# Pausing the weight prefetch at the start, a copy of the norm's broadcast, and a new placing of background work in an eight-core two-layer decoder step

## The chip, the cores and the metric

The kernel runs on the eight cores of one Trainium2 chip. Every core runs the same program on its own prompt sequence (2048 tokens) and its own 16 sample sequences (128 tokens), with the same weights. The metric is the device time in microseconds of the slowest core. A profile is of one execution; its trace is that of the slowest core.

## The reference

```
for l in 0, 1:
    sh1, sc1, g1, sh2, sc2, g2 = silu(c) @ w_ada[l] + b_ada[l]     # modulation, per sequence
    h = rmsnorm(x, norm_mix[l]) * (1 + sc1) + sh1
    l = 0:  a, xin, b, c = h @ w_in0;  mix = [pooling(a), b * conv3(c * xin)] @ w_out0
    l = 1:  u, v = gelu(h @ w_uv1);    mix = (u * (tril(W_s) rmsnorm(v) + b_s)) @ w_out1
    x = x + g1 * mix
    h = rmsnorm(x, norm_ffn[l]) * (1 + sc2) + sh2
    ga, va = split(conv3(h @ ffn_up[l]));  x = x + g2 * ((gelu(ga) * va) @ ffn_down[l])
y = rmsnorm(x, norm_final)
```

The width is 1024, the inner width of the channel mixer 2816. Besides y the last rows of the pooling and convolution inputs are returned.

## The kernel before

Everything is kept feature-major: 128 features on the partitions, tokens along the free dimension, eight such blocks k (or m) for the width. The 2048 prompt tokens are two streams of 1024: A (with the 128 sample tokens behind it, 1152 columns, tiles `xa`, `ha`) and B (`xb`, `hb`). A token tile ti is 512 columns (ti 0 and 1), ti 2 is the samples. The program is a fixed order of operations; semaphores follow from what each reads and writes. The stages alternate: mixer0(A), mixer0(B), ffn(A), ffn(B), mixer1(A), mixer1(B), ffn(A), ffn(B). In the trace these begin at about 95, 208, 332, 617, 864, 977, 1089 and 1375 us.

Each engine executes its own queue in order. PSUM holds three pairs of 512 columns (`pp`, given out in turn by `newpair`), one bank `pS` for sample work and one bank `pN` for modulation, sums and the norm's broadcast.

Weights: `WStream` (lines 295 to 356) knows the order of all uses. It has NS_W slots of 128x2048 bf16 (`wsl`). `free` marks a slot, the next `tick` issues the next transfers of that order into all free slots, on POOL's queue, since the transfer casts f32 to bf16. Loads of x and state and all stores go through SP's queue.

A norm (`g_stats`, `g_norm`, `g_apply`, lines 486 to 536): ScalarE squares x into h (`sq_main`), TensorE sums them by matmuls against ones into `pN`, the DVE and POOL make x^-0.5 of it (`rstd_pow`, tile `rs`), TensorE spreads the result of one token tile over all partitions with a matmul against the identity, again into `pN` (`bcast`, two blocks of instructions in the trace for each matmul since it is f32), and the DVE multiplies x by scale and by `pN` (tile `bg`), ScalarE adds the shift and writes h. For ti 2 three DVE operations do it. The final norm (`g_fin_apply`) writes staging slots in `ha` instead and stores them.

Norms of the other stream and modulation pieces (`g_ada`: two weights, 32 small matmuls) are generators, fed into a stage as background: `bg_stage` takes an early list (one piece per call at once) and a later list that runs once the stage is armed (`bg_arm`). At each `pump()` so many pieces are taken that all are done at the last but one call (line 436). `bg_end` empties what is left.

ffn (lines 998 to 1126) goes over 22 steps j. Step j: up-projection of c = 1 (`up(j, 1)`), background, perhaps one unit of a down-projection from the queue Q, then `up(j, 0)`. For each, ScalarE evacuates PSUM into E and scales into Y, the DVE adds the two other taps of the convolution (`tap`), ScalarE applies gelu, and the DVE writes the product (`mult`) into a slot of R. A down unit (`Unit`) has 2x2 accumulation groups of 512 columns and two `residual` updates. The down-projection runs in thirds of 8, 7 and 7 slots; each third gives four units. So units stand in steps 1 to 4 (from the mixer before), 9 to 12 and 16 to 19; the last third goes to the next stage. In the last ffn it is done at the end, by token tile (lines 1095 to 1126), with the final norm behind it. The start (`program`, from line 1151) loads x, computes four modulation pairs, and norms stream A.

Of the kernel before, what the change touches and what calls it, by code (L numbers as in the profile page):

```python
# [16 lines left out]
EPS = 1e-6  # L17
NS_W = 8
# [134 lines left out]
def build_program():  # L153
# [50 lines left out]
    bg_t = sb("bg", [128, 4, 512])  # L204
    wsl = [sb(f"wsl{i}", [128, 2048], BF16) for i in range(NS_W)]
    tms_t = sb("tms", [128, 2, 16, 8])
    par_t = sb("par_t", [128, NPAR])
    ct_t = sb("ct_t", [128, 8, 17])
# [45 lines left out]
    def slotK(s, c0=0, n=1184):  # L254
        return RK(s * RW * 2 + c0 * 2, n * 2)

    def Rslot(s, c0, n):
        return R_t[:, s * RW + c0: s * RW + c0 + n]
# [36 lines left out]
    class WStream:  # L295
# [4 lines left out]
        def reset(self):  # L300
            self.i = 0
            self.issued = 0
            self.busy = [None] * NS_W
            self.slot_of = {}
            self.later = []

# [18 lines left out]
        def tick(self):  # L325
# [6 lines left out]
            while self.issued < len(self.specs) and None in self.busy:  # L332
# [94 lines left out]
    def pump():  # L427
# [8 lines left out]
        target = -(-n * BG["c"] // max(1, c - 1))  # L436
# [48 lines left out]

    def g_apply(st, ti, which):
        sh, sc = (0, 8) if which == 0 else (24, 32)
        off = ti * 512
        if ti < 2:
            for k0 in range(0, 10, 2):  # L490
                if k0 < 8:
                    for k in (k0, k0 + 1):
                        stt(bg_t[:, k % 4, :], st.x[:, k, off:off + 512], modp(sc + k), pN[:, 0:512], ALU.mult, ALU.mult,
                            xK(st, k, ti) + [NK, ("mod", sc + k)], [("bg", k % 4)])
# [6 lines left out]
        else:  # L501
            tt(bgs_v, st.x[:, :, 1024:1152], pN[:, 0:128].unsqueeze(1).to_broadcast([128, 8, 128]), ALU.mult,
               [("x", 0, k, 2) for k in range(8)] + [NK], bgk01)
# [8 lines left out]
    def g_stats(st):  # L512
        for ti in range(2):
# [7 lines left out]
        for ti in range(3 if st.samp else 2):  # L521
            sums(st, ti)
# [4 lines left out]
        yield  # L527

    def g_norm(st, which):
        yield from g_stats(st)  # L530
        for ti in range(3 if st.samp else 2):
            bcast(ti)
            yield
            yield
# [5 lines left out]

    fst = {"n": 0}
    stg_a = ha_t[:, :, :].rearrange("p k n -> p (k n)").bitcast(F32)

    def stage_slot(n=1):
        i = fst["n"]
        if i + n > 9:
# [8 lines left out]
    def g_fin_apply(st, ti):  # L555
        off = ti * 512
        if ti < 2:
            for k in range(8):
                o, ks = stage_slot()
                stt(o, st.x[:, k, off:off + 512], par(P_NFIN + k), pN[:, 0:512], ALU.mult, ALU.mult,  # L560
                    xK(st, k, ti) + [NK, "par"], ks)
                store(yp_d[:, k, st.i * 1024 + off: st.i * 1024 + off + 512], o, ks[:1])
                if k % 2:
                    yield
        else:
            o, ks = stage_slot(2)
            o3 = o.rearrange("p (k n) -> p k n", n=128)
# [757 lines left out]
```

How the kernel before makes its waits and increments, by code:

```python
            def body(e, ops=ops, eng=eng):  # L134
                for op in ops:
                    for y in op.need:
                        if y.dma:
                            e.wait_ge(lane_sems[(y.eng, y.lane)], 16 * (y.gen + 1))
                        else:
                            e.wait_ge(sems[y.eng], y.val)
                    ins = op.fn(e)
                    if op.dma:
                        ins.then_inc(lane_sems[(eng, op.lane)], 16)
                    elif op.sig:
                        ins.then_inc(sems[eng], 1)
```

## Time and profile before

| | us |
|---|---|
| median of 3 runs | 1673.34 (1672.23 to 1675.02) |
| the profiled execution | 1670.87 |
| its span, slowest core | 1669.2 (all cores 1661.5 to 1669.2) |

```profile
PE 1452.5 (87%) x9238; PEld 756.7 (45%) x9238; DVE 1024.3 (61%) x1010; ACT 789.7 (47%) x955; POOL 275.4 (16%) x676
PE   1146998699799999999998898989899999998976
PEclk9987999799999999999999999999999999999988
```

PE is TensorE's matmul, PEld its weight load, ACT ScalarE, DVE VectorE, POOL GpSimd. The digits are tenths of busy time in 40 slices of the span, PEclk the granted TensorE clock.

### The profile page before, as it was taken

Reading aid. Unit: us, or ns where it says so; the run is one execution under the profiler, and the core shown is the slowest. Engines: PE = TensorE matmul, PEld = TensorE weight load, DVE = VectorE, ACT = ScalarE, POOL = GpSimd, SP = SyncE. Lnnn points to the kernel's source line nnn. Section 1 sums busy time; section 2 is a strip of 40 time slices with the busy share of each in tenths; the row PEclk is TensorE's granted clock in tenths of the full one; section 3 lists DMA queues with packets and bytes.
Section 4 is the critical chain, followed back from the end, with each engine's and each line's share of the span. In section 5 each row is a group of like instructions: output and inputs, shape, how many; then the busy total and the mean of one; then the engine's idle time right before and its main releaser. Section 6 shows DMA issues by size and latency. Waiting matters only on the chain.

```text
span 1669.2 us, 26305 instructions; the slowest of 8 cores (1661.5 to 1669.2 us)
## 1 busy us (share of the span) xinstructions
PE 1452.5 (87%) x9238; PEld 756.7 (45%) x9238; DVE 1024.3 (61%) x1010; ACT 789.7 (47%) x955; POOL 275.4 (16%) x676
## 2 busy tenths in 40 slices
PE   1146998699799999999998898989899999998976
PEld 0123444255454555444455566544454544444433
DVE  0153463656668867667864533566658777677775
ACT  1243314444737554655653523535636464745342
POOL 2000121111011112221222110111111111222110
PEclk9987999799999999999999999999999999999988
DMA  9941764468444567744543452535444444445522
GB/s 177 237 98 22 129 112 84 78 121 151 78 84 90 93 126 124 124 66 70 88 71 64 91 90 39 89 70 96 83 86 86 89 83 80 71 76 109 103 54 101
DMA packets 73317, 157.95 MB, mean 95 GB/s; under 512 B 8546, under 2 KB 34658, under 8 KB 73188
## 3 DMA queue, kind: packets, MB, share of 16 engines
q0 software_dynamic: 33984, 120.34, 43.0%
q1 hardware_dynamic: 39204, 35.93, 7.7%
q8 instruction: 75, 1.23, 0.3%
q14 instruction: 54, 0.44, 0.1%
HBM read 258.71 MB, written 17.85 MB: 166 GB/s over the span
## 4 chain that ended last, share of the span: by engine, by line
PE 68%; ACT 10%; DVE 8%; issue 6%; SPq 4%; DMA 3%; POOL 0%; DVEq 0%; ACTq 0%; POOLq 0%
PE pp L367 61%; PE pS L367 4%; SPq L399 4%; ACT Y L383 4%; DVE Y L386 4%; PE pN L367 3%; ACT E L383 3%; ACT hb L383 2%; ACT ha L383 2%; DVE bg L386 1%; DMA E<-stf 1%; DVE R L390 1%; DMA xa<-xp 1%; DMA R<-stp 1%; DVE ha L386 1%
## 5 line engine op out<-in xcount | busy, mean ns | idle before, releaser
L386 DVE SCALAR_TENSOR_TENSOR Y<-E,par_t,Y 128x1184 f32<-128x1184 f32 (+1 forms) x368 | 501.6, 1366 | 322.3 <-ACT Y L383 309.7
L367 PE MATMUL pp<-R,wsl 128*128 128x512 bf16 x1920 | 426.6, 380 | 13.2 <-DVE R L390 11.7
L367 PE MATMUL pp<-ha,wsl 128*128 128x512 bf16 x1792 | 421.0, 389 | 0.4 <-DVE xa L386 0.4
L367 PE MATMUL pp<-hb,wsl 128*128 128x512 bf16 x1792 | 400.2, 383 | 4.4 <-DVE xb L386 2.1
L383 ACT ACTIVATE E<-pp 128x1024 f32<-128x1024 f32 x192 | 195.7, 1020 | 374.2 <-PE pp L367 364.9
L367 PEld LDWEIGHTS pp<-R,wsl 128*128 128x128 bf16 x1920 | 186.3, 98 | 233.1 <-issue 17.7
L367 PEld LDWEIGHTS pp<-hb,wsl 128*128 128x128 bf16 x1792 | 176.0, 99 | 217.2 <-issue 14.5
L367 PEld LDWEIGHTS pp<-ha,wsl 128*128 128x128 bf16 x1792 | 174.5, 100 | 195.2 <-issue 20.4
L383 ACT ACTIVATE Y<-E,par_t 128x1184 f32<-128x1184 f32 (+1 forms) x184 | 240.2, 1307 | 31.8 <-DVE R L390 11.9
L390 DVE TENSOR_TENSOR R<-Y 128x1184 bf16<-128x1184 f32 (+1 forms) x88 | 114.6, 1303 | 6.9 <-ACT Y L383 6.3
L367 PE MATMUL pS<-ha,wsl 128*128 128x128 bf16 x896 | 71.1, 224 | 49.4 <-ACT E L383 24.5
L383 ACT ACTIVATE Y<-Y 128x1184 f32<-128x1184 f32 (+1 forms) x88 | 97.8, 1111 | 25.3 <-DVE Y L386 25.2
L386 DVE SCALAR_TENSOR_TENSOR xa<-pp,mod,xa 128x1024 f32<-128x1024 f32 x64 | 79.9, 1278 | 29.3 <-PE pp L367 29.3
L386 DVE SCALAR_TENSOR_TENSOR xb<-pp,mod,xb 128x1024 f32<-128x1024 f32 (+1 forms) x72 | 81.6, 1161 | 24.2 <-PE pp L367 24.2
L367 PEld LDWEIGHTS pS<-ha,wsl 128*128 128x128 bf16 x896 | 59.3, 100 | 75.3 <-issue 58.9
L393 POOL COPY cffn<-E 128x2 f32<-128x2 f32 x88 | 34.9, 397 | 345.4 <-ACT E L383 345.4
L383 ACT ACTIVATE Y<-pp 128x1024 f32<-128x1024 f32 x33 | 33.6, 1018 | 118.0 <-PE pp L367 90.1
L383 ACT ACTIVATE E<-pS 128x128 f32<-128x128 f32 x92 | 24.4, 265 | 114.5 <-PE pS L367 102.9
L393 POOL COPY ffp<-E 128x2 f32<-128x2 f32 x88 | 36.6, 416 | 246.4 <-ACT E L383 246.4
L383 ACT ACTIVATE ha<-xa 128x512 bf16<-128x512 f32 (+1 forms) x85 | 49.0, 642 | 53.3 <-DMA xa<-xp 53.3
L355 POOL DMA_DIRECT2D wsl<-ffn_up x88 | 46.9, 533 | 153.0 <-PE pp L367 65.4
L367 PE MATMUL pN<-ident,rs 128*128 128x128 f32 x170 | 29.9, 326 | 41.4 <-DVE bg L386 26.4
(98 smaller groups left out, 970.6 us busy)
## 6 DMA issues: line engine op xcount, KB each, us to landing
wsl<-ffn_up POOLq DMA_DIRECT2D x88, 512.0 KB, 5.7
wsl<-w_ada POOLq DMA_DIRECT2D x48, 512.0 KB, 8.3
wsl<-ffn_down POOLq DMA_DIRECT2D x32, 448.0 KB, 5.2
wsl<-w_in POOLq DMA_DIRECT2D x16, 512.0 KB, 10.2
wsl<-w_out POOLq DMA_DIRECT2D x16, 512.0 KB, 7.5
wsl<-ffn_down POOLq DMA_DIRECT2D x16, 512.0 KB, 5.9
wsl<-w_uv POOLq DMA_DIRECT2D x16, 512.0 KB, 5.6
yp<-ha SPq DMA_DIRECT2D x32, 256.0 KB, 3.1
```

The source lines that it names most:

```text
L355: add("pool", lambda e, s=s, src=src, n=n: e.dma_start(out=wsl[s][:, 0:n], in_=src), writes=[("w", s)], dma=True)
L367: add("pe", lambda e, l=l, r=r, i=i: e.matmul(out_ap, lhsT=l, rhs=r, start=(start and i == 0), stop=(stop and i == n - 1)), reads=rk, writ ...
L383: add("act", lambda e: e.activation(out=out, in_=in_, func=func, **kw), reads=reads, writes=writes)
L386: add("dve", lambda e: e.scalar_tensor_tensor(out=out, in0=in0, scalar=scalar, in1=in1, op0=op0, op1=op1), reads=reads, writes=writes)
L390: add(eng, lambda e: e.tensor_tensor(out=out, in0=in0, in1=in1, op=op), reads=reads, writes=writes)
L393: add("pool", lambda e: e.tensor_copy(out=out, in_=in_), reads=reads, writes=writes)
L399: add("sp", lambda e: e.dma_start(out=out, in_=in_), reads=reads, writes=writes, dma=True)
```

## The change

1. Weight slots: 7 instead of 8. The start's prefetch stops after nine transfers (`W.limit`) and goes on after the statistics of stream A's last tiles. `ct_t` is loaded into Y[0].
2. `rcopy` copies the broadcast of a token tile from `pN` to an SBUF tile `rstd`; all applies read that. `g_stats` now holds all broadcasts and copies, the applies follow.
3. In ffn, `pump` is called only in steps with a down unit, four times (one between its two halves `pe_a` and `pe_b`); in other steps there is `W.tick` alone. `Unit.emit` has a pump between its halves too. The target is reached at nine tenths of the calls.
4. The modulation pairs 20 to 23 of layer 0 move from the second mixer0 to the early list of the first ffn, and pair 12 of layer 0 moves ahead of the norm.
5. End: two units of the second third are kept back until after the last up-projection; the last third goes over token segments of 512, 256 and 256 columns, each with its own sums, broadcast and finals. The products of steps 20 and 21 lie in free space of `ha`; the staging slots are 6 instead of 9.

```diff
-NS_W = 8
+NS_W = 7
@@ WStream
-            while self.issued < len(self.specs) and None in self.busy:
+            while self.issued < min(len(self.specs), self.limit) and None in self.busy:
@@ pump
-        target = -(-n * BG["c"] // max(1, c - 1))
+        target = -(-n * BG["c"] * 10 // max(1, 9 * c))
@@ norm
+    def rcopy(ti):
+        n = 512 if ti < 2 else 128
+        act(rstd_t[:, ti * 512:ti * 512 + n], pN[:, 0:n], AF.Copy, [NK], [("rstd", ti)])
-                        stt(bg_t[:, k % 4, :], st.x[:, k, off:off + 512], modp(sc + k), pN[:, 0:512], ALU.mult, ALU.mult,
+                        stt(bg_t[:, k % 4, :], st.x[:, k, off:off + 512], modp(sc + k), rst(ti), ALU.mult, ALU.mult,
@@ g_stats
         yield
         yield
+        yield
+        for ti in range(nt):
+            bcast(ti)
+            yield
+            yield
+            rcopy(ti)
+            yield
@@ ffn
         for j in range(22):
+            W.tick()
             slot = W.get(("up", l, j))
-            pump()
-            tap(j, 1, 1)
             u = None
-            if j >= 1 and Q:
+            if j >= 1 and Q and not (last and j > 17):
                 u = Q.pop(0)
                 nemit += 1
-                u.pe()
+            if u is not None:
+                pump()
+            tap(j, 1, 1)
+            if u is not None:
+                u.pe_a()
                 u.dve_samp()
+                pump()
+                u.pe_b()
                 pump()
...
-            if nemit == ncarry:
-                bg_arm()
-            pump()
             pre(j + 1, 1)
+            W.tick()
             up(j, 0, slot)
             W.free(slot)
+            if u is not None:
+                if nemit == ncarry:
+                    bg_arm()
+                pump()
@@ end of the last ffn
+        for i in range(2):
+            u = Q.pop(0)
+            u.pe_a()
+            u.pe_b()
+            if i == 0:
+                tap(21, 0, 1)
+                tap(21, 0, 0)
+                gelu(21)
+                mult(21)
+            u.dve()
+            W.tick()
...
+        segs = ((0, 512), (512, 256), (768, 256))
...
+        for si, (c0, n) in enumerate(segs):
+            for m in range(8):
+                pr, hh = halfbank()
+                gemm(PP[pr][:, hh * 512:hh * 512 + n], PK(pr, hh),
+                     [(wap(slots[m // 2], k, m % 2), Rslot(s, c0, n)) for k, s in enumerate(js)],
+                     [("w", slots[m // 2])], [slotK(s, c0, n) for s in js])
...
+                if si > 0 and m == 2:
+                    seg_sums(si - 1)
+                if si > 0 and m == 6:
+                    seg_bcast(si - 1)
+                if m >= 6 or si == 2:
+                    fin_pop(1)
+        fin_pop(8)
+        seg_sums(2)
+        fin_pop(8)
+        seg_bcast(2)
+        fin_pop(99)
@@ program
+        W.limit = 9
         W.tick()
...
         rstd_pow(4, 5)
+        W.limit = 10 ** 6
+        W.tick()
         bcast(1)
+        rcopy(1)
+        bcast(2)
+        rcopy(2)
         run(g_apply(A_, 1, 0))
-        bcast(2)
         run(g_apply(A_, 2, 0))
...
-        bg_stage("m0A", [], ada_gens(0, 8, 12) + norm_gens(B_, 0) + ada_gens(0, 12, 20), True)
+        bg_stage("m0A", [], ada_gens(0, 8, 14) + [g_mix(g_norm(B_, 0))] + ada_gens(0, 14, 20), True)
...
-        bg_stage("m0B", [], ada_gens(0, 20, 24) + norm_gens(A_, 1), False)
+        bg_stage("m0B", [], norm_gens(A_, 1), False)
...
-        bg_stage("f0A", ada_gens(1, 0, 8), norm_gens(B_, 1) + ada_gens(1, 8, 12), False)
+        bg_stage("f0A", ada_gens(0, 20, 24) + ada_gens(1, 0, 8), norm_gens(B_, 1) + ada_gens(1, 8, 12), False)
```

## Rows read from the trace of the kernel before

**Rows 1.** Spans and granted clocks of all cores, the slowest core.

```profile
core 1: 1669.2 us, clock 0.963
```

**Rows 2.** Busy time by stretch (start:end, length, engines, granted clock, DMA share, GB/s).

```profile
0.00:95.00 95.00, 13.47 (x218) 11.31 (x218) 15.91 (x27) 23.05 (x35) 12.76 (x44) 1.00 0.88 186
95.00:208.00 113.00, 83.19 (x669) 45.28 (x670) 50.54 (x78) 40.37 (x65) 11.83 (x29) 0.85 0.49 87
208.00:332.00 124.00, 102.33 (x610) 50.11 (x608) 69.17 (x73) 43.68 (x56) 23.61 (x41) 0.91 0.51 90
332.00:617.00 285.00, 271.26 (x1816) 140.44 (x1817) 197.05 (x174) 153.29 (x183) 44.91 (x133) 0.98 0.59 108
...
1089.00:1375.00 286.00, 273.95 (x1649) 138.71 (x1650) 198.85 (x168) 154.26 (x185) 40.53 (x121) 0.98 0.46 85
...
1614.00:1669.20 55.20, 31.92 (x193) 16.13 (x191) 31.25 (x41) 14.34 (x20) 2.37 (x3) 0.78 0.22 83
```

**Rows 3.** Chain that ended last, an undisturbed stretch (start, us, what).

```profile
754.74 41.44 PE pp L367 x192
```

**Rows 4.** Timeline of the start (start, us, engine, line, operation, idle time before).

```profile
44.56 0.63 ACT L383 ACTIVATE ha<-xa 128x512 bf16<-128x512 f32 x1 [4.74 <-DMA xa<-xp]
...
78.54 1.57 ACT L383 ACTIVATE ha<-xa 128x512 bf16<-128x512 f32 x2 [1.34 <-DMA xa<-xp]
...
95.32 1.01 PE L367 MATMUL pS<-ha,wsl 128*128 128x128 bf16 x8 [4.27 <-DVE ha L390]
```

**Rows 5.** DMA queues, 0 to 45 us (packets, MB, share of 16 engines).

```profile
q0 software_dynamic: 1464, 5.36, 74.5%
q1 hardware_dynamic: 1701, 2.56, 23.5%
```

**Rows 6.** The same view, 65 to 70 us.

```profile
q1 hardware_dynamic: 822, 1.46, 97.5%
```

**Rows 7.** Timeline of the first mixer pass, TensorE behind holes.

```profile
123.54 1.01 PE L367 MATMUL pS<-ha,wsl 128*128 128x128 bf16 x8 [6.26 <-ACT R L383]
...
159.59 2.04 PE L367 MATMUL pN<-ident,rs 128*128 128x128 f32 x8 [11.75 <-DVE bg L386]
```

**Rows 8.** Timeline, end of the second mixer pass and entry of the channel mixer.

```profile
317.95 0.77 PE L367 MATMUL pN<-ident,rs 128*128 128x128 f32 x2 [4.86 <-DVE bg L386]
...
332.37 1.01 PE L367 MATMUL pS<-ha,wsl 128*128 128x128 bf16 x8 [7.64 <-DVE ha L390]
333.18 5.73 PE L367 MATMUL pp<-ha,wsl 128*128 128x512 bf16 x16
```

**Rows 9.** Timeline, a channel-mixer step without a down unit.

```profile
444.76 2.17 ACT L383 ACTIVATE hb<-xb 128x512 bf16<-128x512 f32 x4
...
447.25 0.61 PE L367 MATMUL pS<-ha,wsl 128*128 128x128 bf16 x8 [2.16 <-ACT E L383]
```

**Rows 10.** Timeline, the last channel mixer and the end.

```profile
1542.07 1.81 PE L367 MATMUL pN<-ident,rs 128*128 128x128 f32 x8 [5.00 <-DVE ha L386]
...
1624.37 15.59 PE L367 MATMUL pp<-R,wsl 128*128 128x512 bf16 x64 [6.00 <-DVE R L390]
...
1654.42 1.72 PE L367 MATMUL pN<-ones_bf,hb 128*128 128x1 bf16 x32 [3.71 <-DVE ha L386]
...
1659.97 5.36 DVE L386 SCALAR_TENSOR_TENSOR ha<-xb,par_t,pN 128x512 f32<-128x512 f32 x8 [3.56 <-PE pN L367]
```

**Rows 11.** Groups by line and shape (count, busy us, mean ns, idle before).

```profile
L386 DVE SCALAR_TENSOR_TENSOR Y<-E,par_t,Y 128x1024 f32<-128x1024 f32 x184 | 234.8, 1282 | 138.0 <-ACT Y L383 131.0 <-POOL E L393 1.7
L383 ACT ACTIVATE E<-pp 128x1024 f32<-128x1024 f32 x192 | 195.7, 1020 | 374.2 <-PE pp L367 364.9 <-POOL E L393 8.7
...
L386 DVE SCALAR_TENSOR_TENSOR xb<-pp,mod,xb 128x1024 f32<-128x1024 f32 x56 | 69.5, 1278 | 11.3 <-PE pp L367 11.3
...
L386 DVE SCALAR_TENSOR_TENSOR bg<-xa,mod,pN 128x512 f32<-128x512 f32 x64 | 43.5, 742 | 5.9 <-PE pN L367 5.9
```

**Rows 12.** DMA issues of the page (count, KB each, us to landing).

```profile
wsl<-ffn_up POOLq DMA_DIRECT2D x88, 512.0 KB, 5.7
```

More of the change, by code:

```diff
@@ L539, in norm_gens, with g_mix, g_seq @@
         return [g_norm(st, which)]
+    def g_mix(*gens):
+        gens = list(gens)
+        while gens:
+            for g in list(gens):
+                try:
+                    next(g)
+                    yield
+                except StopIteration:
+                    gens.remove(g)
+    def g_seq(gens):
+        for g in gens:
+            yield from g
     fst = {"n": 0}
@@ L999, in ffn @@
         n = st.cw
-        slot_n = lambda j: (base + j) % NR
+        slot_n = lambda j: NR + j - 20 if last and j >= 20 else (base + j) % NR
         def ub(j, c):
@@ new lines, in ffn, with halfbank, seg_sums @@
+        slots = [W.get(("down", l, 2, mp)) for mp in range(4)]
+        js = [slot_n(j) for j in range(THIRD[2], 22)]
+        segs = ((0, 512), (512, 256), (768, 256))
+        fq = []
+        half = [0]
+        def halfbank():
+            if half[0] % 2 == 0:
+                half.append(newpair())
+            half[0] += 1
+            return half[-1], (half[0] - 1) % 2
+        def seg_sums(si):
+            c0, n = segs[si]
+            for c in range(c0, c0 + n, 128):
+                gemm(pN[:, c // 128:c // 128 + 1], [NK], [(st.h[:, k, c:c + 128], ones_bf[:, 0:1]) for k in range(8)],
+                     ["ones"], [[("hs", k, si)] for k in range(8)])
+            add("dve", lambda e, a=c0 // 128, z=(c0 + n) // 128: e.tensor_scalar(
+                out=rs_t[:, a:z], in0=pN[:, a:z], scalar1=1.0, scalar2=EPS, op0=ALU.mult, op1=ALU.add),
+                reads=[NK], writes=[("rst", si)])
+            tt(rs_t[:, c0 // 128:(c0 + n) // 128], rs_t[:, c0 // 128:(c0 + n) // 128], nh_t[:, 0:n // 128], ALU.pow,
+               [("rst", si), "nh"], [("rst", si)], eng="pool")
@@ new lines, in seg_bcast @@
+        def seg_bcast(si):
+            c0, n = segs[si]
+            if si == 0:
+                bt, bk = pS[:, :], [SK]
+            else:
+                pr, hh = halfbank()
+                bt, bk = PP[pr][:, hh * 512:(hh + 1) * 512], PK(pr, hh)
+            for c in range(0, n, 128):
+                t = (c0 + c) // 128
+                gemm(bt[:, c:c + 128], bk, [(rs_t[:, t:t + 1].to_broadcast([128, 128]), id_t[:, :])],
+                     [("rst", si), "ident"])
+            for k in range(8):
+                fq.append((k, c0, n, bt[:, 0:n], bk))
```

154 lines of the change are left out of this document (72 added, 82 removed).

## The prediction

> **What bounds the kernel now.** I read the spans and granted clocks of all cores first, then the busy time by stage, then the timeline wherever TensorE's share dips, and last the timeline of the two ends. The slowest core's span is 1669.2 us at a mean granted clock of 0.963 [rows 1]. By stage [rows 2] the reader sees two kinds of stretch. In the channel mixers (332 to 617, 1089 to 1375) TensorE is busy for 271.3 of 285 and 274.0 of 286 us: they are TensorE-bound with small holes. The first 95 us hold 13.5 us of TensorE work, the first mixer passes leave 29.8 of 113 and 21.7 of 124 us idle, and the last 55.2 us hold 31.9 us of work. One full-speed 512-column matmul takes 41.44/192 = 0.216 us [rows 3]. Reading every hole after 95 us off the timeline (the larger ones stand in rows 7 to 10) gives 107 us idle, and at least 23 us more in which matmuls run at half rate (granted clock at 1.2 GHz instead of 2.4) after a long hole; it shows in rows 2 as a clock of 0.85 and 0.91. So this is a change about holes: TensorE's work itself stays the same.
>
> **Start: the fetch pause.** Until 95.3 us TensorE waits for h of the whole first token tile. The chain: the last square of the second half of x is at 78.5, while the squares of the first half end at 45.2 [rows 4]. The x loads crawl because the weight queue holds 74.5% of the DMA time and they get 23.5% [rows 5]: 2.56 MB in 45 us. Alone, the same queue moves 1.46 MB in 5 us [rows 6]. The nine weights that the limit still allows are 9 x 0.524 MB; at 5.36 MB in 43 us (rows 5) they end near 2 + 38 = 40 us. By then some 2.4 of the 5.43 MB that precede and make up x_A have landed (xa 16 x 0.262, samples 0.52, parameters 0.26, state 0.38); the other 3.0 MB take 10 us at 0.29 MB/us, so x is complete at about 51 instead of 78. What is late next is ScalarE: squares of half 0 end at 41, sums, power and the last modulation piece 4 us as now (44.6 to 48.1), broadcast 2, copy 0.6, apply 5.5 to about 53, then nine squares 6 us, sums and power 2.7, two broadcasts and copies 4, apply of half 1 5.4, apply of the samples 3.7: about 74. Term: 95.3 - 74.3 = -21 us. Bounds: -12 if the x queue reaches only two thirds of that rate, -24 if the copies hide. Behind the pause: six weights are issued at about 61 behind the POOL power of half 1, and at 3.1 to 3.8 us each they land up to 80 to 84; the first pair is needed at 79, the third at about 88. I charge 1.5 us for this.
>
> **rstd copied to SBUF.** Now the broadcast of the next token tile overwrites pN and so waits, at the head of TensorE's queue, until the DVE has read it eight times. That is the 11.75 us hole at 159.6 [rows 7], 4.86 at 317.9 [rows 8] and 5.00 at 1542.1 [rows 10]; beside these stand 2.92 at 300.0 and 1.7 at 176. The copy releases pN after one ScalarE read. It adds 2 or 3 copies per norm, eight norms, 0.57 us each by half of the 1.02 us row [rows 11], on an engine that is under half busy. Its own wait is new: where copy and next broadcast fall into one background call right behind an up-projection, TensorE waits for the ScalarE work queued before the copy (about 1.0 + 1.3 us of evacuation and scaling, plus 0.6). Twelve such borders, perhaps one in four badly placed, about 3 us each: +9 us, bounds 0 and +30. The Trainium skill, "VectorE: DVE Perf Modes", Rules for kernel authors, advises to copy PSUM to SBUF first where many operations read it, and "Perfetto Trace Analysis", Optimizing Scalar/DVE Operations, gives 125 ns of access for the DVE on PSUM and 60 on SBUF; an estimate from it is 8 x 0.065 = 0.5 us saved per tile on the DVE. The rows here show no such difference at 1024 columns: 1278 ns with a PSUM operand, 1282 without [rows 11], so I keep 0.74 us per apply.
>
> **Mixer passes.** First pass A: 11.75 us plus about 2 of half rate behind it, 1.7 at 176, 1.8 and 1.7 of half rate at 180. In the hole at 123.5 [rows 7] the ScalarE evacuation stands behind twelve squares; three modulation pairs instead of two now come before the norm, so about four squares remain ahead: -4 and 2.4 of half rate. A hole of 5.81 us at 116, where a state load stands behind weights, stays. Together -25, less 3.5 for new waits and weights; I take -18. First pass B, ending at 333: 2.92 + 4.86 + 7.64 us of hole [rows 8], the last because the norm's sample piece is only reached when the stage has ended; the new target finishes at nine tenths of the calls and the modulation pieces are gone from this stage. With 6 us of half rate (5.73 for sixteen matmuls that take 3.45): 21.8, less 2.5 new, -19. Second pass: the same hole of 4.45 at 1089 with 2.9 of half rate behind it and 1.9 at 1047 (-7), and 1.2 to 2.8 in pass A (-2).
>
> **Channel mixers.** A step without a down piece is 7.8 us on TensorE; the DVE needs 4 x 1.45 + 1.39 = 7.2 of it. Four squares (2.17 us) in the ScalarE queue delay the sample evacuation and TensorE stops 2.16 us [rows 9]. Such holes: 4.23 + 1.7 half rate, 2.15, 2.16, 2.53, 1.34 in the first A; 2.16, 2.15, 2.15 + 1.1, and four of 1.30 in the second. In a step with a down piece some 8 us more of TensorE work covers them, except in the call after the second up-projection, one of four. So -11 and -10. In the B passes: 3.7 us (-2.5) and, in the last, 1.5 + 5.0 and 1.8 of half rate (-6.5). What the steps must take: a B step with a down piece has DVE 4 x 1.28 + 1.22 + 2 x 1.28 = 8.9 us [rows 11] and with up to 5.5 us of apply 14.4 against 13.0 to 13.9 on TensorE, for three steps: +4 us, inside the allowance below.
>
> **End.** Now the last third of down starts at 1624.4 after 2.5 and 6.0 us of hole [rows 10], because it waits for the last product; 10.4 us pass from the last up-projection (1614.0) to it. Two kept-back units are 56 x 0.216 = 12.1 us of work and cover it, so the gemm starts at 1614.0 (the two units left the earlier steps, so this clock does not move). It takes 112 x 0.216 = 24.2 us plus 2.3 of sums and broadcasts. In the last two segments the DVE has to do 16 updates of 256 columns (0.75 down to about 0.45), 8 finals of 512 and 16 of 256: about 24.8 us in all; the last segment ends for it near 27 us, eight finals 3.3, sums and power 2.0, broadcast 1.0, eight finals 3.5, store 3: 1614 + 40 = 1654 against 1669.2. Term -15, bounds -9 and -18. Cutting 16 instructions into 32 costs here 16 x 0.2 us, by 742 ns for 512 and 1278 for 1024 columns [rows 11]. The Trainium skill, "Perfetto Trace Analysis", Optimizing Scalar/DVE Operations, speaks against small operations on a loaded engine; its 60 to 125 ns each would make that 1 to 2 us.
>
> **Sum.** 21 + 18 + 19 + 11 + 2.5 + 2 + 7 + 10 + 6.5 + 15 = 112. Allowance for new waits not placed above (rest of the copy waits, loaded DVE steps): +10. So -102 on the span: 1567.2. The profiled execution took 1670.87, 1.7 more than its span, and the median 1673.34 lies 2.5 above that: 1571.4, taken as 1571.
>
> **Seven slots.** In a channel-mixer step two weights are used in 14 us; the median landing of an up weight is 5.7 us [rows 12], so five slots ahead are ample. The tight place is the first four steps of the first A mixer, where the moved modulation pairs make it four weights in 15.6 us of TensorE time: 4 x 3.1 to 3.8 = 12.4 to 15.2 us of DMA plus 1.3 of states. Cost 0 to +8; I take 0, nearer to the 0.59 share of the stage in rows 2.
>
> **Rivals.**
> (a) The holes move. Broadcasts wait for copies at most borders (12 x 3 = 36) and the filled B steps become DVE-bound: about 35 us of the sum return, 1606. For it: ScalarE works in order, and several holes of this kind stand in the trace. Against: both engines are at half load and three PSUM pairs buffer. 0.20.
> (b) The start gives only half, since x stays slow or because the weights resumed at 61 us compete with x_B and make TensorE wait in the first pass: +12, 1583. 0.13.
> (c) Slower: seven slots starve TensorE. Place: the channel-mixer steps. If each of 88 steps waits 1.2 us for its weight, the 106 us are lost and the time is 1677. It decides when a weight takes longer from free slot to landing than five slots of lead, some 35 us; only the crowded start shows such times (landings up to 36). 0.03.
> (d) The change does not do what it says: the background work is not finished inside the down steps and is emptied at the stage ends as before. Then start and end remain, 36 us: about 1637. 0.04.
> (e) Better: none of the allowance is needed and half rate vanishes: 1557. 0.10.
> The forecast has 0.50.
>
> **Range and chances.** 1552 to 1606 holds the forecast, (a), (b) and (e) up to their edges. Faster by over 0.2% (3.3 us, about what a measurement of this kernel tells from no change): all but (c) and a sliver: 0.96; within 0.2%: 0.01; slower: 0.03.
>
> **What would show it.** First full-width matmul at 72 to 78 us and x landed near 51; no TensorE wait on "DVE bg" before a broadcast; no hole at the entry of the channel mixers; steps without down pieces at 7.8 us; last gemm without a hole, 40 us from the last up-projection to the end. TensorE waits on a weight, or on ScalarE before ident matmuls of over 20 us in total, would make it wrong.

## The result and the profile after

The changed kernel takes 1606.44 us (median of 4, 1605.11 to 1610.66) against 1674.18 (median of 4, 1672.23 to 1679.15) for the kernel before: ratio 0.9595, 95% interval 0.9568 to 0.9623. So 67.7 us are gained where 102 were forecast (1571 against 1673.34), and the time lies 0.4 us above the upper end of the range, 1552 to 1606. Ratios, here and below, leave out executions in which a whole die ran longer at a lower granted clock (in one of the kernel before, the four cores of one die read 0.80 to 0.81 in the mean and it took 1912.55 us).

Spans and granted clocks of the quickest and the slowest core of the changed kernel; they answer to [rows 1]:

```profile
core 5: 1590.0 us, clock 0.977
...
core 7: 1605.1 us, clock 0.971
```

The cores now end 15.1 us apart, before 7.7. Busy time and the slices of the page:

```profile
PE 1447.7 (90%) x9294; PEld 759.8 (47%) x9294; DVE 1028.4 (64%) x1027; ACT 803.8 (50%) x986; POOL 291.0 (18%) x677
...
PE   1368899799999999999997998899999999999997
...
PEclk9979999999999999999998999999999999999998
```

TensorE's busy time is nearly unchanged (1447.7 us, 1452.5 before): what was gained is nearly all hole. By stage, from one stage's first full-width matmul to the next one's (start:end, length, busy us of PE, PEld, DVE, ACT, POOL, then granted clock, DMA share, GB/s); answers to [rows 2]:

```profile
0.00:75.70 75.70, 14.23 (x226) 12.10 (x227) 16.07 (x27) 23.74 (x38) 12.16 (x43) 1.00 0.97 208
75.70:188.90 113.20, 85.52 (x663) 45.28 (x661) 50.47 (x77) 41.80 (x67) 13.09 (x31) 0.86 0.64 112
188.90:297.80 108.90, 97.21 (x555) 47.70 (x554) 66.37 (x69) 44.99 (x59) 22.44 (x35) 0.95 0.42 75
297.80:577.50 279.70, 270.67 (x1875) 140.81 (x1873) 200.49 (x178) 154.95 (x186) 50.35 (x137) 0.99 0.66 117
```

The first pass still leaves 27.7 of 113.2 us idle. The second leaves 11.7, before 21.7 of 124. The table sets each term of the sum beside what the slowest core of each kernel shows.

| stage | before, core 1 | after, core 7 (all cores) | difference | forecast |
|---|---|---|---|---|
| start | 96.1 | 75.7 (74.8 to 76.4) | -20.4 | -21 |
| first mixer pass A | 111.7 | 113.2 (106.3 to 116.3) | +1.5 | -18 |
| first mixer pass B | 125.4 | 108.9 (107.9 to 109.3) | -16.5 | -19 |
| first ffn A | 284.0 | 279.7 (279.7 to 284.8) | -4.3 | -11 |
| first ffn B | 242.1 | 246.2 (242.8 to 246.2) | +4.1 | -2.5 |
| second mixer pass A | 118.4 | 117.7 | -0.7 | -2 |
| second mixer pass B | 112.4 | 111.4 | -1.0 | -7 |
| second ffn A | 279.5 | 267.8 | -11.7 | -10 |
| second ffn B and end | 299.6 | 284.5 | -15.1 | -21.5 |
| sum | 1669.2 | 1605.1 | -64.1 | -112, with allowance -102 |

The two columns are different cores, and one core can mislead. In the mean over all eight the start goes from 93.6 to 75.6 us (-18.0), the first mixer pass A from 110.2 to 109.7 (-0.5), the first ffn A from 286.5 to 281.1 (-5.4), the first ffn B from 242.5 to 243.7 (+1.2), and the last stage with the end from 300.4 to 283.3 (-17.1).

Half of the miss is one stage, the first mixer pass A. Timeline of the start and the first passes on TensorE (start, us, engine, line, operation, and in brackets the idle time before and what ended it); answers to [rows 4, 7, 8]:

```profile
74.94 1.01 PE L375 MATMUL pS<-ha,wsl 128*128 128x128 bf16 x8 [8.59 <-DVE ha L398]
...
90.24 0.58 PE L375 MATMUL pN<-sc_t,wsl 128*128 128x17 bf16 x16 [3.48 <-DMA wsl<-w_ada]
...
93.39 0.58 PE L375 MATMUL pN<-sc_t,wsl 128*128 128x17 bf16 x16 [2.56 <-DMA wsl<-w_ada]
...
96.79 1.01 PE L375 MATMUL pS<-ha,wsl 128*128 128x128 bf16 x8 [2.83 <-DMA wsl<-w_in]
...
106.08 0.61 PE L375 MATMUL pS<-ha,wsl 128*128 128x128 bf16 x8 [3.17 <-ACT R L391]
...
133.03 1.13 PE L375 MATMUL pN<-ident,rs 128*128 128x128 f32 x8 [1.81 <-ACT rstd L391]
...
152.23 1.01 PE L375 MATMUL pS<-ha,wsl 128*128 128x128 bf16 x8 [4.80 <-ACT R L391]
...
175.12 1.00 PE L375 MATMUL pN<-sc_t,wsl 128*128 128x17 bf16 x32 [6.57 <-DVE mod L398]
...
297.05 1.01 PE L375 MATMUL pS<-ha,wsl 128*128 128x128 bf16 x8 [7.21 <-DVE ha L398]
```

The 11.75 us hole before a broadcast has become 1.81 us behind the copy. But three weights now end holes of 8.87 us together, the modulation matmul at 175 waits 6.57 us (no such hole was there before), and the entry hole at 297 has stayed (7.64 before). The holes behind `ACT R` (a ScalarE evacuation) are 3.17 and 4.80 us, before 6.26: that wait has moved, not gone. The lower level of the clock (1.2 GHz) costs a little more too: TensorE is busy 85.5 us with the 663 matmul records of the pass, 82.2 us with the 663 before. What the hole at 175 waits for, on the DVE:

```profile
170.29 3.01 DVE L394 SCALAR_TENSOR_TENSOR Y<-E,par_t,Y 128x1184 f32<-128x1184 f32 x2 [4.84 <-ACT Y L391]
173.41 1.43 DVE L398 TENSOR_TENSOR R<-R,Y 128x1024 bf16<-128x1024 f32 x2
174.75 0.22 DVE L398 TENSOR_TENSOR mod<-pN,par_t 128x68 f32<-128x68 f32 x1
```

The 0.22 us add that releases `pN` stands in order behind two convolution taps and a product. Waits of TensorE over the whole span (engine and tile, on what: us in total, times, longest):

```profile
PE pN L375 <- DMA wsl<-w_ada: 36.0, 8, 11.6
PE pN L375 <- ACT ha L391: 24.6, 22, 7.7
PE pS L375 <- DVE ha L398: 16.2, 3, 8.6
PE pN L375 <- ACT hb L391: 14.4, 22, 3.3
PE pS L375 <- ACT E L391: 10.5, 8, 2.9
...
PE pN L375 <- DVE mod L398: 7.5, 3, 6.6
...
PE pN L375 <- ACT rstd L391: 6.0, 5, 1.8
```

The first two lines are mostly of the start, where the modulation pieces wait for their weights and the sums for the squares. The copies cost TensorE 6.0 us of direct waiting in all. The end has no hole before its gemm; answers to [rows 10]:

```profile
1563.83 1.89 PE L375 MATMUL pp<-R,wsl 128*128 128x512 bf16 x8
1565.56 0.59 PE L375 MATMUL pp<-ha,wsl 128*128 128x512 bf16 x2
```

The gemm begins near 1564.4, 40.7 us before the end.

### The profile page after: what moved, and what is told of

It reads as the page before. It is cut to its first block, busy times and chain, and to the rows that moved or that the text cites. A ratio compares the mean times of both kernels' runs of the same rounds, so it can differ in the third digit from the quotient of the medians.

```text
span 1605.1 us, 26628 instructions; the slowest of 8 cores (1590.0 to 1605.1 us)
## 1 busy us (share of the span) xinstructions
PE 1447.7 (90%) x9294; PEld 759.8 (47%) x9294; DVE 1028.4 (64%) x1027; ACT 803.8 (50%) x986; POOL 291.0 (18%) x677
## 4 chain that ended last, share of the span: by engine, by line
PE 70%; DVE 9%; ACT 8%; issue 5%; DMA 4%; SPq 3%; POOL 1%; DVEq 0%; ACTq 0%; POOLq 0%
PE pp L375 63%; PE pS L375 4%; DVE Y L394 3%; SPq L407 3%; PE pN L375 2%; ACT Y L391 2%; ACT E L391 2%; DMA E<-stf 2%; ACT ha L391 2%; DMA o_pool_s<-R 2%; ACT hb L391 1%; DVE bg L394 1%; DVE R L398 1%; DVE bg L398 1%; DVE xb L394 1%
## 5 line engine op out<-in xcount | busy, mean ns | idle before, releaser
L375 PE MATMUL pp<-ha,wsl 128*128 128x512 bf16 (+1 forms) x1840 | 428.2, 385 | 3.1 <-DVE xa L394 3.1
L375 PE MATMUL pp<-R,wsl 128*128 128x512 bf16 (+1 forms) x1928 | 423.1, 376 | 0.9 <-ACT E L391 0.5
L375 PEld LDWEIGHTS pp<-ha,wsl 128*128 128x128 bf16 x1840 | 178.2, 100 | 197.8 <-issue 18.6
L394 DVE SCALAR_TENSOR_TENSOR xb<-pp,mod,xb 128x1024 f32<-128x1024 f32 (+2 forms) x80 | 83.5, 1066 | 25.4 <-PE pp L375 25.4
L401 POOL COPY cffn<-E 128x2 f32<-128x2 f32 x88 | 39.2, 445 | 284.8 <-ACT E L391 284.8
L375 PE MATMUL pN<-sc_t,wsl 128*128 128x17 bf16 x768 | 23.9, 172 | 43.0 <-DMA wsl<-w_ada 36.0
```

What stands on the lines that cost most here:

```text
L375: add("pe", lambda e, l=l, r=r, i=i: e.matmul(out_ap, lhsT=l, rhs=r, start=(start and i == 0), stop=(stop and i == n - 1)), reads=rk, writ ...
L394: add("dve", lambda e: e.scalar_tensor_tensor(out=out, in0=in0, scalar=scalar, in1=in1, op0=op0, op1=op1), reads=reads, writes=writes)
L401: add("pool", lambda e: e.tensor_copy(out=out, in_=in_), reads=reads, writes=writes)
```

## The experiments

Each result is the ratio to the kernel before, measured beside it on the same chip, with its 95% interval. The changed kernel was not measured again beside its variants, so "instead of" and "in the changed kernel" compare traces of different groups; the kernel before had medians of 1672.5 to 1676.1 us in them. Stage lengths are read from the trace of every core. In many of these kernels a pair of cores shows, within one execution, a granted clock of 0.81 over about 148 us of the second mixer pass and the ffn behind it; those cores end 12 to 20 us later and set the time. Stage lengths are therefore given for the cores without it; the section on the hardware has the rows.

**Parts of the change on the kernel before.** The pause alone:

```
+        W.limit = 9
         W.tick()
...
+        W.limit = 10 ** 6
+        W.tick()
         bcast(1)
```

> The kernel before with the fetch pause alone (limit of nine transfers until the statistics of stream A's last tiles; eight slots). Both theories: the first full-width matmul comes at about 76 instead of 96 us. Theory 'late weights' (the six transfers that resume at 62 us make TensorE wait in the first mixer pass): the first mixer pass (111.7 us long before) grows by 5 to 12 us, and the whole gains only 8 to 15 us: 1659 to 1666. Theory 'order' (what the first pass lost in the changed kernel comes from its background order, not from weights): the first pass keeps 110 to 112 us and the whole gains 19 to 21 us: about 1654.

Measured: 0.9903 (0.9875 to 0.9932), 1659.5 us, as the theory of late weights had it. The start is 75.3 us in the mean of the cores, 18 less, and the first pass is 112 to 119 us against 108 to 112; on five of the eight cores it has a new hole behind a weight, 1.9 to 4.4 us. So of 18 us at the start 5 are given back at once. The smaller ring alone, `NS_W = 7`:

> The kernel before with seven weight slots instead of eight, nothing else. My theory: five slots ahead are ample, within 2 us of the kernel before, except that the start prefetches one weight less (0 to 3 us faster there). Rival 'slots': TensorE waits on weights in the channel mixers and the time grows by 5 us or more.

Measured: 1.0003 (0.9988 to 1.0019). The start is 4 us shorter in the mean (15 weights are issued before the last tile of x_A has landed, 16 before), and the first pass 3 us longer (113.5 against 110.2), with a hole of 1.3 to 3.2 us behind a weight on every core. Seven slots cost nothing in the whole, but they too move lateness from the start into the first pass.

**The pause in the changed kernel.** Without it (`W.limit = 9` left out), and with the fetch resumed after the first copy (the two lines moved from behind the second `rstd_pow` to behind `rcopy(0)`):

> The changed kernel without the pause. 'Late weights': the start is 17 to 20 us longer again, but the first mixer pass loses its holes that end with a weight landing (8.8 us in the slowest core) and the half-rate stretches behind them, so the whole is only 5 to 12 us slower than the changed kernel: 1611 to 1618. 'Order': the first pass stays at 106 to 116 us and the whole is 18 to 20 us slower: about 1625.

> The changed kernel, with the pause lifted behind the first broadcast copy (about 48 us, when the x loads have about 3 us to go) instead of behind the statistics of the last tiles (62 us). 'Late weights': no TensorE wait on a weight in the first mixer pass, that pass 8 to 12 us shorter in the slowest core and 2 to 5 us in the others, start longer by no more than 2 us: 1594 to 1600, and a smaller spread of the cores. 'Order': within 3 us of the changed kernel.

Measured: 0.9738 (0.9665 to 0.9811) and 0.9642 (0.9576 to 0.9707). Without the pause the start is 83 to 88 us and the first pass 104.6 to 106.1 on every core, with at most 1.0 us of hole behind a weight. Resumed early: 76.5 to 84 and 104.3 to 106.8, with at most 1.8. The stage lengths are those of "late weights", except that the early resume costs 6 us at the start and not 2; the times lie above its forecasts, those of executions with cores at 0.81 most of all. The cores at 0.97 end at 1598 to 1604 and 1594 to 1604 us, as in the changed kernel (1590 to 1605). The sum of start and first pass is 181 to 194 us over the cores of all three, in the mean 185.3 in the changed kernel, 190.3 without the pause and 187.2 with the early resume: most of what the pause takes from x it gives to the weights, and some 5 us are left, on the core where the sum is largest only 1 (192.7 and 193.7). Without the pause the start is already 8.6 us shorter than in the kernel before: only 13 weights are issued before x_A has landed. TensorE's waits in the first pass of the kernel without a pause, core 0:

```profile
PE pS L375 <- ACT R L391: 8.1, 3, 4.8
PE pN L375 <- DVE mod L398: 7.0, 2, 6.6
PE pN L375 <- ACT hb L391: 4.4, 4, 3.3
```

These stay in every variant. Against the kernel before the same pass is some 5 us shorter (105.3 against 110.2 in the mean); that is what its edits are worth when no weight is late.

Next, the six resumed weights are made to follow the last tile of x_A, and x_B to follow them:

```
+        W.reads = xK(A_, 7, 1)
         W.tick()
...
-            load(xb_t[:, k, 0:512], ..., reads=[("mod", 15)])
+            load(xb_t[:, k, 0:512], ..., reads=[("mod", 15)] + wlast)
```

> The changed kernel, but the first six weights after the pause are ordered to start when the last tile of segment A's x has landed (about 20 us earlier than now), and segment B's x waits until those six have landed; nothing of x_A is delayed. Theory (the first pass's missing gain is weights that come late after the pause): start stays 75 to 77 us on all cores, the first pass falls from 106 to 116 us to 104 to 107 us on all cores, the holes that weight transfers end there (8.9 us on the slowest core) go below 2 us, the cores end within 9 us of each other and the slowest core is at 1592 to 1600 us, as long as the granted clock stays near 0.975. Rival (the pass is set by the modulation chain and half-rate stretches): the pass keeps 110 us or more on the slowest core with other holes, and the time stays 1604 to 1610 us. Rival (the gain is given back to the clock): the first pass falls, but some cores show 0.81 over a stretch of 100 us or more, and the time is 1608 to 1622 us.

Measured: 0.9788 (0.9769 to 0.9807), none of the three. The first pass is 120 to 130 us. The edit does what it was meant to: on core 7 the six weights have landed by 77.3 us, in the changed kernel by 93.3. But TensorE still waits for a weight, 6.8 to 8.4 us on every core, now for the next one of `w_in`, issued at 82.7 us and landed at 95.3. So the pause alone doesn't make the weights late. TensorE's two largest waits at 76 to 130 us, core 7 of this kernel:

```profile
PE pS L376 <- ACT R L392: 15.6, 2, 13.5
PE pS L376 <- DMA wsl<-w_in: 6.8, 1, 6.8
```

ScalarE's waits in the same stretch, first this kernel, then the changed one, core 7 of both:

```profile
ACT R L392 <- DMA R<-stp: 27.7, 1, 27.7
```

```profile
ACT R L391 <- DMA R<-stp: 14.0, 2, 13.4
```

SP's queue holds, in this order, the x_B loads, the store of pool group 0's state and the load of group 2's state into the same tile. Holding x_B back holds the state back, and ScalarE stands 27.7 us at the copy that goes into it. The same wait is there in the changed kernel, 13.4 us; the prediction had entered TensorE's hole behind it (5.81 us at 116) as one that stays, and not followed it. So it was a suspect of its own. Groups 2 and 3 get tiles of their own, loaded in the start:

```
-        exts = [rsp_f32(o, 368) for o in (4864, 0)]
+        exts = [rsp_f32(o, 368) for o in (4864, 0, -4864, -2432)]
```

> The changed kernel, but the states of pool groups 2 and 3 are loaded in the start into tiles of their own, so their loads no longer wait for the stores of groups 0 and 1. Theory (this reuse holds ScalarE 13.4 us at 87 to 100 us on the slowest core, and with it the projections behind): the ACT wait for the state load is gone, the first pass falls by 3 to 9 us on every core (98 to 110), the slowest core to 1597 to 1603 us if no 0.81 stretch appears. Rival (the weights after the pause end the same hole a moment later): the ACT wait goes, weight holes grow by as much, the pass keeps 106 to 116 us and the time 1604 to 1610 us.

Measured: 0.9704 (0.9677 to 0.9732); the rival by its stages, while the time is set by cores at 0.81. First pass 110 to 117 us on the cores without 0.81 in it, holes behind weights 6 to 12 us (1.4 to 9.4 in the changed kernel). ScalarE's waits and TensorE's in the same stretch, core 7:

```profile
ACT R L391 <- PE pS L375: 21.4, 5, 11.5
```

```profile
PE pN L375 <- DMA wsl<-w_ada: 6.1, 2, 3.6
PE pS L375 <- DMA wsl<-w_in: 3.4, 1, 3.4
PE pS L375 <- ACT R L391: 3.2, 1, 3.2
```

ScalarE no longer waits for the state but for TensorE, and TensorE for weights, 9.5 us. The state wait ran beside the weight wait: taking it away did not shorten the pass (114 us in the mean of these cores, 110 in the changed kernel).

**Order and density of the background.** The norm of B ahead of pair 12 again, as before (`ada_gens(0, 8, 12) + norm_gens(B_, 0) + ada_gens(0, 12, 20)`):

> The changed kernel with the background order of the first mixer pass as before (pairs 8 and 10, norm B, then four pairs 12 to 18, instead of three and three). Theory 'packed pieces': the hole of 6.6 to 7.1 us in which a modulation matmul waits on the DVE's update of the pair before comes from pieces taken back to back behind the norm. With four pairs behind the norm it stays or grows (7 to 14 us in all), the squares come one call earlier and the hole 'ACT R' grows by 2 to 5 us: first pass 108 to 116 us, time 1606 to 1612. Rival 'the move did it': the hole was made by moving pair 12 ahead, so it goes: time 1598 to 1602.

Measured: 0.965 (0.961 to 0.9689), 1617.7 us, first pass 120 to 127.5, 14 us longer in the mean, more than either side had: the one moved pair is worth 11 us and more, and the hole behind the modulation add is the same 6.6 us. The old target (`-(-n * BG["c"] // max(1, c - 1))`) in the changed kernel:

> The changed kernel with the old target of the planner: background pieces spread over all steps of a stage but the last instead of over nine tenths of them. Theory (the 6.57 us hole at 175 us, where a modulation matmul waits for the modulation add of the pair before, comes of pieces fed too densely near the end of the pass): the hole falls below 4 us, the first pass by 2 to 4 us, the second pass and ffn A of layer 0 lose 0 to 3 us as entries wait longer; time 1603 to 1610 us. Rival (the hole comes of taps ahead of the add on VectorE, however dense the pieces are): the hole stays at 6 to 7 us and the later entries get longer: 1608 to 1618 us.

Measured: 0.9771 (0.9744 to 0.9798); the rival: the cores without 0.81 end at 1609 to 1616 us in the trace, inside its range, and the time, 1632.5 us, is set by cores that read 0.81. The hole before the modulation matmul is 7.4 us, the first pass 106 to 116 as it was, and the second pass 115.6 instead of 108.9, the second mixer pass B 114 to 117 instead of 111. The row of the channel mixer's entry, core 0:

```profile
295.44 1.01 PE L375 MATMUL pS<-ha,wsl 128*128 128x128 bf16 x8 [11.89 <-DVE ha L398]
```

Within the changed kernel, finishing at nine tenths shortens the entry hole from 11.9 to 7.2 us but does not remove it; it was 7.64 in the kernel before, so with the other edits it had grown. The pumps in every ffn step again (the old loop body, with `pe_a` and `pe_b` together):

> The changed kernel with the pumps of the channel mixers where they were (three per step in all steps, none between the halves of a down unit). My theory: the background work in steps without a down unit makes TensorE wait on the sample evacuation again: first A channel mixer +5 to 8 us (280 to 286 or so), second +8 to 12 (266 to 276), last B +1 to 3: time 1620 to 1628. Rival: those holes went by the earlier norm target and the copy, not by the place of the pumps: within 4 us of the changed kernel.

Measured: 0.9792 (0.9742 to 0.9841), 1639.3 us. First ffn A 289 to 299 instead of 280 to 285, first ffn B 253 to 255 instead of 243 to 246, second ffn A 273 to 276 instead of 266 to 268, the last unchanged: some 30 us, where the theory had 14 to 23. The first two are longer even than in the kernel before (284 to 288 and 242 to 244), so together with the other edits the old places cost more than they did there.

The samples' token tile first in every apply (`for ti in ((2, 0, 1) if st.samp else (0, 1))`):

> The changed kernel with the sample tile normed first instead of last, in the norms of stream A and at the start. Theory 'DVE backlog at the entry': the hole before the first sample matmuls (7.2 us at the entry of the first channel mixer, 8.6 at the start) waits for the last DVE operation of a norm, not for missing calls, so it shrinks when that operation is not the samples': start 71 to 72 instead of 75 us, second pass 4 to 8 us shorter, time 1594 to 1600 where the granted clock stays at full. Rival: the DVE is late for anything at that place and the wait moves to the full-width matmuls: within 3 us of the changed kernel.

Measured: 0.9607 (0.9575 to 0.964), 1610.0 us; the rival, nearly. The start falls to 71 us, and the first pass grows by about as much, to 113 to 117.5. The second pass falls to 103 to 104, the entry hole is gone, and the first ffn A takes 289 to 295 us instead of 280 to 285: TensorE waits there for ScalarE's evacuation instead, 10 us at one place. The hole moves and grows.

The last modulation pair of the first pass at the head of the second (based on the kernel of the next group, the copy in the first mixer passes only):

> The kernel with the copy in the first mixer passes only, and the last modulation pair of the first pass (pair 18) moved to the head of the second pass. Theory (the hole at 175 us comes of two pairs fed close together behind VectorE's taps at the end of the pass): the hole of 6.6 to 7.0 us is gone, the first pass is 6 to 8 us shorter on every core (97 to 107 instead of 104 to 113), the second pass takes 2 to 4 us more, and cores at a clock of 0.97 end 2 to 6 us earlier than without the move. Rival (the hole belongs to the end of the pass, whichever pair stands there): hole and pass unchanged, the second pass 3 us longer, and cores at 0.97 end 3 us later.

Measured: 0.962 (0.9579 to 0.9661); the rival. Core 3 of this kernel:

```profile
170.22 1.01 PE L375 MATMUL pN<-sc_t,wsl 128*128 128x17 bf16 x32 [6.57 <-DVE mod L398]
```

The same 6.57 us before the pair that is now last: the hole belongs to the end of the pass. The second pass is 2 to 5 us longer. Last, pairs 20 to 23 back in the second pass of the changed kernel:

> The changed kernel with the modulation pairs 20 to 23 of layer 0 back at the head of the second mixer pass. Theory (they cost in the ffn pass about what they cost in the mixer pass, 2 to 5 us): second pass 111 to 115 us instead of 108, ffn A of layer 0 275 to 279 us instead of 280 to 284, time 1604 to 1610 us. Rival (in the ffn pass they delay the carried pieces and the entry): ffn A falls by 7 us or more while the mixer pass grows by 3, time 1600 to 1604 us.

Measured: 0.9624 (0.9568 to 0.9679). The second pass is 113 to 117 us (108 to 109), the first ffn A 275 to 278 (280 to 285). So the move costs about 5 us in the ffn, which the forecast had entered at nothing, and gains about 6 in the second pass.

**The copy.** Without it, applies and finals read `pN`, with broadcast and apply of a token tile in turn again:

> The changed kernel without the copy: applies read pN, each broadcast stands ahead of its apply as before. My theory, by the holes that end with 'DVE bg' or 'DVE ha' before an ident matmul: first pass +8 to 12 us, second +5 to 8, last channel mixer and others +3 to 8, together 16 to 28: 1622 to 1634. Rival: the time of those holes is taken up elsewhere (the same DVE backlog ends another wait), and no more than 8 us come back.

Measured: 0.969 (0.9653 to 0.9726), 1625.4 us. First pass 118 to 128, second 119 to 120: the copy is worth 12 and 11 us there. TensorE's waits, core 1 of this kernel:

```profile
PE pN L375 <- DVE bg L394: 35.3, 6, 10.6
```

In the first ffn A the copy is worth 5 us more (283 to 289 us without it, 280 to 285 with it). The later stages are shorter without it: first ffn B 241.5 for 243 to 246, second mixer pass B 108.5 for 111, second ffn A 265 for 266 to 268, last ffn with the end 279 to 281 for 282 to 284.5. Next, the copy is kept in the start and the first two passes alone; `True` asks for it, and all later stages go without, the first ffn A too:

```
-        bg_stage("m0B", [], norm_gens(A_, 1), False)
+        bg_stage("m0B", [], norm_gens(A_, 1, True), False)
```

> The changed kernel with the copy of the root broadcast kept only in the start and in the two mixer passes of layer 0; in all later stages the norm reads the broadcast from PSUM again. Theory (the copy gains 23 us in the two mixer passes of layer 0 and costs some 8 us in the stages behind them): first two passes as after (106 to 116, 108), ffn pass B of layer 0 at 241 to 243, mixer pass B of layer 1 at 108 to 109, ffn A of layer 1 at 265 to 267, time 1597 to 1602 us. Rival (stages shift together: what the later stages lose to the copy is only the other side of what the first gained): 1604 to 1610 us.

> The kernel with the copy in the first mixer passes only, once more, for the share of runs that show 0.81 on a pair of cores. Theory (the stretch comes by chance where more cores run the second mixer pass side by side; it adds about 16 us to the cores that show it): runs without it end at 1591 to 1599 us, runs with it at 1608 to 1615 us, and both kinds are seen. Rival (the run before was chance): all at 1591 to 1599 us.

Measured: 0.9586 (0.9485 to 0.9687), the second time 0.9642 (0.9622 to 0.9663). Stages as expected (first ffn B 241 to 243, second mixer pass B 108 to 110, second ffn A 265, last ffn with the end 279 to 281), except that the first ffn A takes 280 to 290, in the mean some 4 us longer than with the copy. A kernel that keeps the copy there too was not tried. Cores at 0.97 end at 1580 to 1596 us against 1590 to 1609 in the changed kernel, some 8 us earlier; but eight of ten executions had a group of cores at a lower clock, all six of the second run among them, and only two were quick, 1592.6 and 1597.5. So neither side of the second forecast held as written: what the runs together show is that both kinds of execution exist, not that quick ones are common. On the median this kernel isn't shown to beat the changed one.

**Combinations.** The weights behind x with this placing of the copy; then the state tiles with it; then the early resume besides:

> The edits of the weights behind x and of the copy in the first mixer only, together. If the two causes are apart, the gains add: slowest core 1585 to 1594 us at a granted clock of 0.97 or more. If one clock sets both (denser work is granted less), some cores show 0.81 over 100 us or more and the time is 1600 to 1615 us.

> State tiles ahead together with the copy in the first mixer passes only. If the two gains are apart they add: stages of the one in the first pass (98 to 110), of the other from the second ffn pass on (241, 114, 108, 265, 240), slowest core 1586 to 1594 us. Rival (denser work on aligned cores is granted less): 0.81 on two or more cores for about 148 us, time 1605 to 1615 us.

> As the one before, and the weight fetch resumes some microseconds earlier, right after the first copy. Theory (late weights set what is left of the first pass): start 76 to 84 us and first pass 95 to 100 us, their sum 3 to 8 us below that of the one before on the slowest core and nearly the same on all cores; 1582 to 1590 us at a clock of 0.97, but 1605 to 1615 us where a pair of cores shows 0.81. Rival (start and first pass trade one for one): sum unchanged within 2 us.

Measured: 0.9755 (0.9736 to 0.9774), 0.9645 (0.9616 to 0.9674), 0.9577 (0.9496 to 0.9659). The first adds a gain of some 9 us on the cores at 0.97 to the loss found for the weights behind x alone. The second has its rival's time. In the last, start and first pass together are 185 to 190 us, in the one before it 186 to 190: start and pass trade one for one, the rival. Its second pass is 106.9 us on the cores at 0.97 and 120 on the six others. One of its executions had no core at 0.81 and took 1592.4 us, the quickest of all.

## Why the prediction was wrong

The direction held, and so did the mechanism of the start, of the copy in the mixer passes and of the end. The step that failed most is the first mixer pass A: -18 forecast, +1.5 measured on the slowest cores, half of what is missing. In the order of the steps:

- **Start, -21: right in size** (-20.4; first full-width matmul at 75.8), less so in its cause. x_A has landed at 54 to 58 us instead of 51, but after 43 us ScalarE no longer waits for it: the squares end at 60.4, then come sums, power, broadcasts and copies, and last the applies. The pause is not the whole of it: without it the changed kernel starts 8.6 us earlier than the kernel before, a part that the sum put down to the pause. Queue shares in the first 45 us [rows 5]:

```profile
q0 software_dynamic: 1296, 4.72, 64.6%
q1 hardware_dynamic: 2677, 3.33, 30.6%
```

- **"I charge 1.5 us for this": wrong.** This is the step that failed first. Late weights end holes of 8.9 us on core 7 and 2.0 on core 5, and the first pass spreads from 106.3 to 116.3 us. The mechanism is the second half of rival (b), priced there at 12 us for the whole; without the pause the holes are 1.0 us at most, with the pause alone (up to 4.4) or seven slots alone (up to 3.2) they appear. Measured by the pass without the pause (105.3), they cost core 7 some 8 us. The time is set by the slowest of eight cores, and the working took one core's weights.
- **First pass A, -18: wrong.** (Its own terms, 25 less 3.5, give 21.5.) Its edits give about 5 us when no weight is late. The broadcast hole did go (11.75 to 1.81), but a modulation matmul waits 6.6 us on the DVE, the waits on `ACT R` (3.17 and 4.80) didn't shrink, and half rate, forecast to fall by some 6, takes 3 us more. Whichever pair is last in the pass meets the hole of 6.6 us. It stands in every variant of the changed kernel, without the copy, with the old order, the old packing (7.4) and the old pumps too, and in none of the kernel before; which edit brought it wasn't found.
- **Moved pairs at no cost: wrong**, about 5 us in the first ffn A. With them -11 would have been -6; it is -4.3 (-5.4 in the mean).
- **Entry hole gone through nine tenths: wrong.** 7.21 us at 297. The sample piece is still last, and putting it first costs more behind.
- **First pass B, -19: nearly** (-16.5), the entry hole being what lacks.
- **Copy waits, allowance +10: mis-sized and misplaced.** Direct waits on `rstd` are 6.0 us. Leaving the copies out of the later stages shortens first ffn B, second pass B and the last stage by 2, 3 and 3.5 us in the mean. The last stage then comes to 20 us below the kernel before, near the 21.5 forecast; the other two stay short of it (-1 for -2.5, -4 for -7). That the applies follow later because all copies come first is argued, not shown. The apply itself takes 745 ns from the copy and 742 from `pN`: the 0.74 us kept in the working was right.
- **Second ffn A, -10, and the end, gemm to end 40 us: right** (-11.7; 40.7). The last stage as a whole gained 15.1 of 21.5, the rest being the copies' (above).
- **Seven slots at nothing: right in the whole** (ratio 1.0003), with 3 us of late weights in the first pass that the start paid for.

The time equals that of rival (a), but its mechanism, broadcasts waiting for copies at most borders and DVE-bound B steps, isn't what happened. The forecast summed every hole that an edit touched as if it vanished and allowed 10 us for what is late next; about 38 us beyond that allowance came back.

## What to carry to other kernels

A pause in a prefetch moves lateness, as a smaller ring does: check the sum of both stretches on all cores, not the start alone. For each hole that goes, take the next thing late in the same queue as its price, and count moved work at full length where it lands. An SBUF copy of a shared PSUM result pays where its bank is asked for again soon (12 and 11 us in two passes), and can cost elsewhere (1 to 3.5 us in each of five later stages): try it stage by stage.

## What the runs showed of the hardware

The granted clock has a third value here. Core 2 of the changed kernel without the pause:

```profile
182.00:250.00 68.00, 68.00 (x322) 31.07 (x321) 34.12 (x35) 15.95 (x24) 11.08 (x19) 0.82 0.52 84
250.00:310.00 60.00, 54.30 (x276) 25.10 (x274) 33.58 (x36) 29.50 (x38) 11.48 (x16) 0.78 0.39 60
```

and core 0 of the same execution:

```profile
182.00:250.00 68.00, 64.13 (x405) 32.30 (x411) 34.22 (x35) 21.00 (x29) 10.86 (x19) 0.97 0.53 84
```

Core 2 reads 0.81 in stretches at 182 to 345 us that add up to 148 us, and is 12 us longer in the second pass and 6 in the ffn behind it. Cores 2, 3, 6 and 7 show it together, the four others don't. In the traces of nine other kernels one, two or three pairs show it, mostly from 155 to 200 us on (the earliest from 80) and for 131 to 155 us in all; it came with any of the pairs. The changed kernel showed it in none of its 4 executions, nor did the kernels without the copy, with the old order and with the samples first (4 each), which all have a longer first pass. On the chip where these three ran, most other kernels showed it in most executions, so it is not the chip alone; whether the changed kernel stays free of it rests on 4 executions. The clock can take from a variant what it had gained: with the copy in the first passes only, 1583.3 us on core 6 and 1615.8 on core 4 in one execution. The Trainium skill, "TensorE: Matmul & The Clock Gate", Part 1, describes such a limit of 13/16 for a whole die once three of its cores run dense matmuls. The value agrees (0.81), and so does the form of the execution of 1912.55 us named with the result, a whole die at 0.80 to 0.81 in the mean. The pairs differ from it: two cores of a die show it while the other two don't, and through the long dense ffn stages, with TensorE 97% busy, the clock reads 0.99 to 1.00. What sets either form off is open.
